# Hybrid decoder step: where the value products of attention and the key turning of GLA stand among the panel matmuls

**Trace summary.** How to read it: one execution, slowest core, us unless ns; L and a number is a source line. 1 busy time by engine, 2 the same in 40 slices (tenths; PEclk the granted TensorE clock), 3 DMA queues, 4 the chain that set the end, 5 groups by cost and what they waited for, 6 DMA issues and landing times.

```text
span 1787.5 us, 33218 instructions
## 1 busy us (share of the span) xinstructions
PE 1731.1 (97%) x12738; PEld 1627.0 (91%) x12738; DVE 1085.6 (61%) x2089; ACT 798.4 (45%) x1544; POOL 783.9 (44%) x510
## 2 busy tenths in 40 slices
PE   8998999999999999999999989999999999999998
PEld 6885998889999999999988869978899999999998
DVE  2758675464688438528537677835647872583472
ACT  5443224564466336426434422336645652463352
POOL 2324351523446446446333324525234563564452
PEclk9999999999999999999999999999999999999999
DMA  4222234214323323413122223341323233234122
GB/s 160 77 78 72 69 82 127 69 37 131 95 67 95 112 60 95 121 39 89 56 80 77 64 73 81 84 136 48 93 85 95 72 95 107 60 95 116 51 57 80
DMA packets 263302, 151.05 MB, mean 85 GB/s; under 512 B 15910, under 2 KB 255594, under 8 KB 263146
## 3 DMA queue, kind: packets, MB, share of 16 engines
q1 hardware_dynamic: 262968, 148.86, 30.0%
q10 hardware_dynamic: 178, 0.07, 0.0%
HBM read 141.53 MB, written 7.37 MB: 83 GB/s over the span
## 4 chain that ended last, share of the span: by engine, by line
PE 81%; DVE 13%; ACT 3%; issue 2%; DMA 0%; POOL 0%; ACTq 0%; DVEq 0%
PE prod L1484 39%; PE prod L1540 8%; PE prod L1541 8%; PE prod L1542 8%; PE prod L1428 2%; PE prod L1429 2%; PE prod L1430 2%; PE aux L1899 1%; DVE scores L2843 1%; PE aux L1887 1%; DVE top L2841 1%; DVE scores L2826 1%; PE aux L1862 1%; DVE aux L2658 1%; ACT w_hi L2038 1%
## 5 line engine op out<-in xcount | busy, mean ns | idle before, releaser
L1923 POOL TENSOR_TENSOR w_lo<-w_raw,w_hi 128x1024 fp32r<-128x1024 f32 (+2 forms) x160 | 369.0, 2306 | 718.7 <-ACT w_hi L2038 706.1
L2038 ACT ACTIVATE w_hi<-w_raw 128x1024 fp32r<-128x1024 f32 (+2 forms) x159 | 162.2, 1020 | 278.9 <-PE prod L1484 247.7
L1484 PE MATMUL prod<-in_hi,w_hi 128*128 128x288 f32 x1024 | 235.6, 312 | 18.9 <-DVE gv_rows L2481 11.3
L1484 PE MATMUL prod<-in_hi,w_lo 128*128 128x288 f32 x1024 | 221.3, 298 | 0.0
L1484 PE MATMUL prod<-in_lo,w_hi 128*128 128x288 f32 x1024 | 220.7, 297 | 0.0
L1540 PE MATMUL prod<-t_hi,ff_hi 128*128 128x288 f32 x704 | 208.6, 296 | 1.1 <-ACT in_sum L2092 0.6
L1484 PE MATMUL prod<-mid_hi,w_hi 128*128 128x288 f32 x960 | 207.7, 298 | 2.0 <-DVE mid_lo L2417 2.0
L1541 PE MATMUL prod<-t_lo,ff_hi 128*128 128x288 f32 x704 | 207.9, 295 | 0.0
L1542 PE MATMUL prod<-t_hi,ff_lo 128*128 128x288 f32 x704 | 207.1, 294 | 0.0
L1484 PE MATMUL prod<-mid_lo,w_hi 128*128 128x288 f32 x960 | 206.3, 296 | 0.0
L1484 PE MATMUL prod<-mid_hi,w_lo 128*128 128x288 f32 x960 | 206.3, 296 | 0.0
(11 more groups left out here) (333 smaller groups left out, 3760.8 us busy)
## 6 DMA issues: line engine op xcount, KB each, us to landing
w_raw<-in_w_in SPq DMA_DIRECT2D x72, 512.0 KB, 4.0
ff_gate<-in_w_ffn_gu SPq DMA_DIRECT2D x44, 512.0 KB, 5.1
ff_up<-in_w_ffn_gu SPq DMA_DIRECT2D x44, 512.0 KB, 3.9
w_raw<-in_w_ffn_down SPq DMA_DIRECT2D x32, 512.0 KB, 3.8
w_raw<-in_w_o SPq DMA_DIRECT2D x16, 512.0 KB, 3.8
w_raw<-in_w_ffn_down SPq DMA_DIRECT2D x16, 384.0 KB, 3.3
k_pages<-in_cache_k SPq DMA_DIRECT2D x32, 128.0 KB, 2.1
v_pages<-in_cache_v SPq DMA_DIRECT2D x32, 128.0 KB, 2.1
```

The costliest lines, as they stand in the source:

```text
L1484: ins = e.matmul(slot(g)[:, h, :], w[:, slot_w, i * P:(i + 1) * P], a[:, i, h * HALF:(h + 1) * HALF], start=first, stop=last)
L1923: e.tensor_tensor(w_lo[:, p % 2, 0:n], w_raw[:, p % RAW_RING, 0:n], w_hi[:, p % 2, 0:n].bitcast(F32), ALU.subtract).then_inc(w_lo_done, 1)
L2038: e.activation(w_hi[:, p % 2, 0:n], w_raw[:, p % RAW_RING, 0:n], ACT.Copy).then_inc(w_hi_done, 1)
```

**Starting point.**

| | before |
|---|---|
| median of 3 runs | 1788.8 us (1788.6 to 1789.45) |
| profiled execution: own time / span | 1789.28 us / 1787.5 us |
| granted TensorE clock, mean | 0.99 of full speed |
| TensorE matmul (PE) busy | 1731.1 us, 97% |
| TensorE weight load (PEld) busy | 1627.0 us, 91% |
| VectorE (DVE) busy | 1085.6 us, 61% |
| ScalarE (ACT) busy | 798.4 us, 45% |
| GpSimd (POOL) busy | 783.9 us, 44% |
| chain that ended last | PE 81%, DVE 13%, ACT 3%, issue 2% |

**Reference program.**

```python
def dsa_attention(q, qi, wi, q_pos, ki_all, topk, gather_kv):
    ...
        logits = jnp.einsum('bqhgd,bqkhd->bqhgk', qg, k_sel.astype(jnp.float32)) * HEAD_DIM ** -0.5
        logits = jnp.where(valid[:, :, None, None, :], logits, -jnp.inf)
        p = jax.nn.softmax(logits, axis=-1)
        o = jnp.einsum('bqhgk,bqkhd->bqhgd', p, v_sel.astype(jnp.float32))
...
def gla_recurrence(q, k, v, log_a, s0):
    ...
        o = jnp.einsum('bhtd,bhde->bhte', qc * jnp.exp(b), S)
        ...
        attn = jnp.einsum('bhtd,bhsd,bhtsd->bhts', qc, kc, decay)
        o = o + jnp.einsum('bhts,bhse->bhte', attn, vc)
        b_last = b[:, :, -1:, :]
        S = jnp.exp(b_last[:, :, 0, :])[..., None] * S + jnp.einsum(
            'bhsd,bhse->bhde', kc * jnp.exp(b_last - b), vc)
```

**Modification.** In attention, the products with the values of a pair of heads move behind the first head of the next pair, into that head's item, and the item's weight is raised by 0.4; `pT_t` gets a third buffer. The last pair's products stand in an item of their own. In GLA, the turning of the next tile's keys joins the item of the tile's output products, and with it the top-k rounds that stood beside it.

```diff
--- before.py
+++ after.py
@@ -336,7 +336,8 @@
     def woven(self, panels, items, merged=None, kept=0):
 
 
-        weights = [FILL.get(item[0][0], 1.0) if item else 1.0 for item in items]
+        weights = [FILL.get(item[0][0], 1.0) + (0.4 if len(item) > 1 and ("attn_pv" in [step[0] for step in item]) else 0)
+                   if item else 1.0 for item in items]
         parts = [(p, i) for p in panels for i in range(KD)]
         if merged is not None:
             parts += [(merged, i) for i in range(4)]
@@ -529,8 +530,8 @@
         for t in range(4):
             rounds_in = TOPK_AT[t]
             items.append([("kv", t)] + topk(rounds_in[0]))
-            items.append([("intra_out", t)] + ([("gscale", t + 2)] if t < 2 else []) + topk(rounds_in[1]))
-            items.append([("kT", t + 1)] + topk(rounds_in[2]))
+            items.append([("intra_out", t), ("kT", t + 1)] + ([("gscale", t + 2)] if t < 2 else [])
+                         + topk(rounds_in[1] + rounds_in[2]))
             items.append([("intra", t + 1)] + ([("sin", 0)] if t == 3 else []) + topk(rounds_in[3]))
         items.append([("intra_out", 4)])
         for r in range(4):
@@ -563,14 +564,19 @@
         order = [(j, h) for j in range(4) for h in range(N_HEADS)]
         self.attn_order = order
         items.append([("heads",)])
-        for j, h in order:
+        def values(j, kv):
+            items[-1].append(("attn_pv", j, kv))
+            if kv == N_KV - 1:
+                items[-1].append(("attn_t", j))
+        for n, (j, h) in enumerate(order):
             items.append([("attn", j, h)])
             if h < 5 and j < 3:
                 items[-1] += [("qk", j + 1, i) for i in ((0, 1), (2,), (3,), (4,), (5,))[h]]
-            if h % 2:
-                items.append([("attn_pv", j, h // 2)])
-            if h == N_HEADS - 1:
-                items[-1].append(("attn_t", j))
+            if n and h % 2 == 0:
+                before, head = order[n - 1]
+                values(before, head // 2)
+        items.append([])
+        values(3, N_KV - 1)
         self.woven(range(split, first["oab"]), items, first["oab"], 3)
         for kt in range(4, KD):
             self.mix_high(kt)
@@ -835,9 +841,8 @@
         k_lo = at("k_lo", [P, 4, 2, 2, P], F32R, off[0])
         v_pages = sub("v_pages", [P, 4, N_PAGES, KV_W])
         p_t = sub("p_t", [P, 2, SEQ])
-        pT_t = sub("pT_t", [P, 2, 4, P])
-        o_pairs = at("o_pairs", [P, 2, KV_W], F32, off[0])
-        sub("o_pairs_kept", [P, ATTN_W])
+        o_pairs = at("o_pairs", [P, 2, KV_W], F32, off[0] + 2 * 4 * P * 4)
+        pT_t = sub("pT_t", [P, 3, 4, P])
         cursor[0] = max(off[0], end1, ar + 2 * turned + 2 * FF_SLOTS * 4 * P * 4)
         small = lambda name, w, rows=P: sb(name, [rows, w])
         sums = sb("sums", [P, 2, 16])
@@ -1897,7 +1902,8 @@
                         for s in range(j + 1):
                             for u in range(2):
                                 ins = e.matmul(aux[64 * u:64 * u + 64, 3, kv * P:(kv + 1) * P],
-                                               kv_rows[:, s, KV_W + kv * HD:KV_W + (kv + 1) * HD], pT_t[:, u, s, :],
+                                               kv_rows[:, s, KV_W + kv * HD:KV_W + (kv + 1) * HD],
+                                               pT_t[:, (j * N_HEADS + 2 * kv + u) % 3, s, :],
                                                start=(s == 0), stop=(s == j), skip_group_check=True)
                         if kv < N_KV - 1:
                             ins.then_inc(pv_done, 1)
@@ -2375,9 +2381,9 @@
                         n = j * N_HEADS + h
                         L = (j + 1) * P
                         e.wait_ge(ready(("pT", j, h)), filled(("pT", j, h)))
-                        if n >= 2:
-                            e.wait_ge(*pv_used(n - 2))
-                        e.activation(pT_t[:, n % 2, 0:j + 1, :].rearrange("p s n -> p (s n)"), aux[:, 2, 0:L],
+                        if n >= 3:
+                            e.wait_ge(*pv_used(n - 3))
+                        e.activation(pT_t[:, n % 3, 0:j + 1, :].rearrange("p s n -> p (s n)"), aux[:, 2, 0:L],
                                      ACT.Copy).then_inc(free(("pT", j, h)), 1)
                         if n + 2 < len(ORDER):
                             exp_head(n + 2)
```

**Outcome.** New time over old: 1.0083, so slower.

The change made the kernel slower: 1804.39 us (1798.45 to 1808.45, 6 runs) against 1788.7 us (1786.16 to 1789.83, 6 runs). The ratio is 1.0083, with a 95% interval of 1.0070 to 1.0097, outside the forecast range and on its other side.

What follows compares the result with a forecast made beforehand. TensorE, busy for 97% of the span, was taken to bound the kernel. 1788.8 - 5.5 (attention waits) - 1 (GLA switches) = 1782.3 us; predicted 1782.5 us, range 1777.5 to 1788.5.

Steps and rivals of the forecast that it cites:

- 5.5 us of waits in attention: Attention: of 8.3 us of TensorE waits expected to go, 5.5 us kept, since a late ScalarE also delays the next softmax.
- 1 us of saved switches in GLA: GLA: eight key turnings now stand next to the output products, saving one matmul-kind switch each, about 1 us.
- The wait that was to go: Attention: value products wait for ScalarE's copy of the pair's second head, 7.1 us in 12 waits; should go.
- The third buffer: Attention: it should also remove the 1.2 us in which a transpose waits for ScalarE's copy.
- the risk named there: GLA: the earlier key turning could wait for VectorE's state update; counted as nothing, as panel matmuls still stand ahead.
- The way to the other side: Strongest slower case, in attention and GLA: three costs together, about 1796 us; chance of slower 0.08.
- dearer switches of the value products: Attention, slower case: value products, parted from the transposes, pay 0.1 us more at each of 32 places.
- late key turning: GLA, slower case: the key turning waits 0.5 us at each of eight places.
- the old wait back at the next head: Attention, slower case: the old wait for ScalarE's copy comes back in full at the next head.

**Why the prediction was wrong.**

The forecast was 1782.5 us, faster by 6.3 us, from 5.5 us of waits in attention and 1 us of saved switches in GLA. The kernel took 1804.39 us, 0.83% more than before.

**Main cause of the loss.** A plan gives each group of small steps a weight, and the panel parts of a stretch are dealt out between the groups by these weights, scaled to their total. The change gave the last value products, a group of their own, the weight 0.8, where they had 0.4. With that the weights of the stretch added up to 0.4 more. By rounding, steps far ahead of the last products slid by one part: in layer 0 the first logits stood behind 273 panel parts and not 274, the fourth GLA norm behind 247 and not 248, and some heads inside attention moved too. With that one weight set to 0.4 and all else of the change kept, the kernel took 1789.58 us, 1.0003 times the time before (0.9994 to 1.0013), against 1.0083 (1.0070 to 1.0097) with 0.8. The forecast priced the raised weight at nothing, without a reason, and with it the steps that it moves. That is the step that failed: its sum had no term for it, and it measured 14.8 us (1804.39 against 1789.58).

**How a shift of one part costs 15 us.** VectorE's scalings of probabilities and its copies of the sample queries, which read and write SBUF, are held while GpSimd subtracts a weight panel (2.4 us); its top-k steps are not (0.69 us for a MAX8 of 512 columns, beside the subtraction as elsewhere). With the change, a scaling of 0.29 us took 1.77 us and ended 0.08 us after GpSimd; 16 scalings took over 0.76 us, where 10 did before; one of eight query copies in each layer was held, so that the copies of both layers took 7.3 us and not 3.0. TensorE then waited 6.2 us for scaled heads (1.8 before) and 5.1 us for the last mask of top-k (1.9 before). The Trainium skill's page "SBUF — State Buffer" (section "Who interferes with whom") states that VectorE and GpSimd share a port pair, that copies and tensor_scalar can take it and steps with two SBUF inputs contend for it with GpSimd's reads, and that whichever issues first has it for its whole instruction while the other is blocked. The runs agree: copies, scalings and a two-input product (2.39 us in place of 0.22) were held to the end of GpSimd's step.

Held scalings are only a part of it. In the first layer the change falls behind the same kernel with that weight at 0.4 by 1.3 us at the last mask, 6.2 us at the second query block and 7.1 us behind the last value products, so the later heads add nothing. In the whole change, with the scaling read from PSUM and the query step still held, no scaling took over 0.75 us and the kernel took 1795.9 us, 8.5 us less. With the weight at 0.4 and the scaling read from PSUM it took 1786.2 us. Those two differ by 9.7 us although no scaling is held in either, so some 5 us of the 14.8 are held scalings. The rest goes with longer waits for the last mask (5.6 against 1.9 us in these two runs), for the low part of the keys (5.1 against 2.5) and for the low part of the panel input at the end of the stretch (4.6 against 3.1), and with the clock. The share of the query copies was not measured alone.

**The clock made it dearer.** After the wait for the mask TensorE's granted clock stood at 0.50 from 288 to 292 us and at 0.67 in the next 4 us, where it had been 0.58 and 1.00; a new stretch partly at half speed followed waits in attention. The part of the clock that was not granted is 1.0% of 1787.5 us before and 1.3% of 1802.2 us after, 17.9 and 23.4 us, so by these rounded means about 5.5 us of the loss are clock at most. Two executions of the change had a mean granted clock of 0.992 and took 1798.45 and 1798.84 us; the kernel before, at the same mean, took 1786.14 to 1790.1 us. So over 8 us of the loss stand without the clock.

**The wait that was to go.** The forecast said that the value products would no longer wait for ScalarE's copies (7.1 us). That held: this wait is gone in every run with the new order. It also said that most of the gain would be kept, 5.5 of 8.3 us. This step failed as well: with the weight at 0.4 nothing measurable was kept (1.0003). The wait moved to the transposes of the next head, which waited 5.0 us for the same copies and not 1.2.

**The third buffer.** The forecast put those 1.2 us down to the two buffers of `pT_t`, to be freed by a third. This was misread: a transpose writes the PSUM bank that ScalarE's copy has to empty, and that bank is still one. With three buffers the wait grew to 4.8 us (5.0 with the weight at 0.4).

**GLA.** The forecast gave 1 us to eight switches saved by the turning of keys beside the output products. With that half of the change alone the kernel measured 1.0003 times the time before (0.9993 to 1.0013), so a gain of 1 us can neither be seen nor ruled out; the risk named there, a wait of the turning for VectorE's state update, was 0.5 us in all.

**The way to the other side** was told as dearer switches of the value products, late key turning and the old wait back at the next head, 1796 us. The last of these came about in large part, the 5.0 us above; the key turning cost 0.5 us and not 4. What the value products' own switches cost was not measured alone. With the weight at 0.4 all of this together left the time where it was, so the loss came by none of the three.

**What to carry to other kernels.**

Where steps are dealt out by weights that are scaled to a total, a weight changed at the end moves steps at the beginning: list the steps of both kernels in order before pricing the moved ones, and keep the total. A wait that is taken from one user of a late copy appears at the next one, so look for what else the copy must release (here a PSUM bank) before counting it as gained. Where VectorE and GpSimd both work from SBUF, look at how close their steps come in time; a distance of 0.15 us (a copy ahead of GpSimd's step by 1.45 or by 1.60 us) decided here whether a copy took 0.19 or 2.31 us.

**What was not expected of the hardware.**

A copy of 64 x 64 numbers, 0.19 us by itself, took 2.31 us when GpSimd's subtraction had begun just ahead of it, and a product with two inputs in its place took 2.39 us. The same scaling read from PSUM takes longer by itself (0.35 us against 0.29 with 128 columns, 0.75 against 0.49 with 512) and was never held in 64 cases; all 16 with 128 columns ran at least in part beside a step of GpSimd and took 0.35 us. The six executions of the change went with the clock: 1798.45 us at a mean granted clock of 0.992, 1808.45 us at 0.985.
